# A transformer and Hyena block on one core: the Hyena gates moved from behind four product sums to behind the first of them

## The chip, the cores and the metric

The kernel runs on one core of a Trainium2 chip. The metric is the device time of one execution in microseconds (us), lower is better. Each engine of the core works through its own list of instructions in order and meets the others at semaphores. The engines are named as the profile names them: PE (TensorE, matrix products), DVE (VectorE), ACT (ScalarE), POOL (GpSimd) and SP (which issues DMA transfers here).

## The reference

One block of a first model is followed by the two layers of a second, on 512 tokens of width 1024. Only the Hyena mixer of the last layer bears on this change:

```python
def hyena_mixer(x, w_in, w_short, ..., d_bias, w_o):
    u = dwconv_centred(x @ w_in, w_short)
    v, g1, g2 = jnp.split(u, 3, axis=-1)
    filt = hyena_filters(length, ...)
    z = v.astype(jnp.float32)
    for o, gate in enumerate((g1, g2)):
        k_f = jnp.fft.rfft(two_sided_kernel(filt[:, o, 0], filt[:, o, 1]), n=n, axis=0)
        z_f = jnp.fft.rfft(z, n=n, axis=1)
        y = jnp.fft.irfft(z_f * k_f, n=n, axis=1)[:, :length]
        z = gate.astype(jnp.float32) * (y + d_bias[o].astype(jnp.float32) * z)
    return z.astype(x.dtype) @ w_o
```

Two long convolutions follow each other, each a transform, a product with a filter's spectrum and a transform back, and behind each stands an elementwise product with a gate.

## The kernel before

All matrix products keep float32 accuracy by splitting each operand into a high and a low part and taking three products (lines L491 to L493: high with high, low with high, high with low). So each operand of PE is first rounded (a `..._hi` tile, mostly by ACT) and then has its rest taken (a `..._lo` tile, mostly by DVE, for weights by POOL). Such a triple is called `mm3`.

The Hyena stage works on four halves, numbered 0 to 3: half = 2 * convolution + channel half, each of 512 channels (four tiles of 128). A half goes through two frequency groups f = 0 and 1, so there are eight steps s = 2 * half + f. For each half and step the stages are:

- `turn` (PE, L914): the transposes of the half's four tiles; ACT rounds (`z_hi`, L1401), DVE takes the rest (`z_lo`, L2102).
- `forward` (PE, 24 matmuls of 128x512 with the tables dft_fwd): the transform, into banks 2 to 5 of `ps` (the PSUM accumulator).
- `odd_parts` (ACT, L1408 and L1409) copies two banks, `butterfly` (DVE, L2114 to L2117) forms differences and sums, `plus_cos` and `plus_sin` (DVE, L2123 to L2130) multiply one half of them with the filter's spectrum in `hy_filter`, POOL does the same with the other (L1597 to L1606), ending with semaphores `v_cos` and `v_sin`.
- `sums` (DVE, L2138): four additions or subtractions of DVE's and POOL's products, in the tile called x_residual. The first two wait for `v_cos`, the last two for `v_sin`. ACT's `prod_hi` (L1421) rounds each, `prod_lo` (DVE, L2145) takes the rests.
- `invert` (PE, 48 matmuls of 128x256 a step with the tables dft_inv), both steps of a half one behind the other, into the same banks 2 to 5. The second step gives the semaphore `back` once for each of four banks.
- `gates` (DVE, L2159): four products, each of one bank of `ps` with a gate tile in SBUF; they wait for `back` and for their gate tile (`branch`), and give `gated`.

The stage's input projections (`branches`, 24 tiles: PE's matmuls act_hi with w_hi and so on, ACT L1371, DVE L1919 and L1921) are spread between these in each engine's list. The order of every list is written out by hand; there is no planner. Around the changed places PE's list reads

```python
invert(0, 0); invert(0, 1); forward(1, 1); turn(2, 0); branches(14, 15)
...
invert(2, 0); invert(2, 1); forward(3, 1); branches(22, 24); invert(3, 0); invert(3, 1)
```

`forward(1, 1)` and `forward(3, 1)` write the four banks that the gates read, so each starts with `PE.wait_ge(S.gated, 4 * half)`: PE waits until the four gates of the half before are done. The two places are called the **first** (step 2: `sums(1, 0)` and `gates(0)`) and the **second** (step 6: `sums(3, 0)` and `gates(2)`). A third pair, `sums(2, 0)` and `gates(1)`, is left as it is.

POOL's list has, beside its products, the rests of the weights (`w_lo`, L1501), ACT's the weights' roundings (`w_hi`, L1056). SP loads the next `hy_filter` once `filter_read` and `v_sin` of the step before are given.

Of the kernel before, what the change touches and what calls it, by code (L numbers as in the profile page):

```python
# [12 lines left out]
ALU = mybir.AluOpType  # L13
# [418 lines left out]
def f32(ap):  # L432
    return ap.bitcast(F32)
# [596 lines left out]
def product_slot(B, s):  # L1030

    half, f = divmod(s, 2)
    return B.ZS[half] if f else (B.YH[:, 0], B.YL[:, 0])
# [625 lines left out]
def vector_program(VE, B, S):  # L1659
# [426 lines left out]
    def hyena():  # L2086
        def branches(low, high):
            for m in range(low, high):
                VE.wait_ge(S.branch_mid, m + 1)
                conv_taps(B.U[:, m, :], branch_bank(m), "hy_short", 3 * m).then_inc(S.branch, 1)  # L2090
# [36 lines left out]
        def plus_sin():  # L2127
            own.mark(VE.tensor_tensor(X[:, 0, :], X[:, 0, :], B.KS[:, 2, :], ALU.mult))
            after(own.mark(VE.tensor_tensor(X[:, 1, :], X[:, 1, :], B.KS[:, 0, :], ALU.mult)))  # L2129
            VE.tensor_tensor(X[:, 0, :], X[:, 0, :], X[:, 1, :], ALU.add).then_inc(S.filter_read, 1)  # L2130

        def sums(half, f):
            s = 2 * half + f
            VE.wait_ge(S.filter_read, s + 1)
            for dst, x1, x2, op, v in ((1, 4, 6, ALU.add, S.v_cos), (5, 4, 6, ALU.subtract, S.v_cos),
                                       (3, 0, 2, ALU.add, S.v_sin), (7, 0, 2, ALU.subtract, S.v_sin)):
                VE.wait_ge(v, s + 1)
                VE.tensor_tensor(X[:, dst, :], X[:, x1, :], X[:, x2, :], op).then_inc(S.prod, 1)  # L2138

        def prod_lo(half, f):  # L2140
            s = 2 * half + f
            high, low = product_slot(B, s)
            for i, (part, dst) in enumerate(PRODUCT_SUMS):
                VE.wait_ge(S.prod_hi, 4 * s + i + 1)
                VE.tensor_tensor(low[:, part, :], X[:, dst, :], f32(high[:, part, :]),  # L2145
                                 ALU.subtract).then_inc(S.prod_lo, 1)
# [5 lines left out]
        def gate(half, m):  # L2152

            order, n = divmod(half, 2)
            view = lambda ap: ap.rearrange("p (t two) -> p two t", two=2)
            y = ps[:, 2 + m, :].rearrange("p (two t) -> p two t", two=2)
            VE.wait_ge(S.back, 4 * half + m + 1)
            VE.wait_ge(S.branch, 8 * (order + 1) + 4 * n + m + 1)
            VE.tensor_tensor(view(B.U[:, 4 * n + m, :]), y, view(B.U[:, 8 * (order + 1) + 4 * n + m, :]),  # L2159
                             ALU.mult).then_inc(S.gated, 1)  # L2160

        def gates(half):
            for m in range(4):
                gate(half, m)
# [10 lines left out]
        branches(7, 8)  # L2175
        plus_sin()
        sums(0, 0)
        branches(8, 9)
        prod_lo(0, 0)
# [5 lines left out]
        plus_sin()  # L2185
        branches(10, 11)
        sums(0, 1)
        branches(11, 12)
        prod_lo(0, 1)
        butterfly(1, 0)  # L2190
        plus_cos(1, 0)
        plus_sin()
        branches(12, 13)
        sums(1, 0)
        gates(0)
        prod_lo(1, 0)
        branches(13, 14)
        butterfly(1, 1)
# [26 lines left out]
        plus_cos(3, 0)  # L2225
        branches(20, 21)
        plus_sin()
        sums(3, 0)
        gates(2)
        prod_lo(3, 0)  # L2230
        branches(21, 22)
        butterfly(3, 1)
# [21 lines left out]
    ffn(1, 2)  # L2254
    norm(3)
    hyena()
    norm(4)
    ffn(2, 4)
# [305 lines left out]
```

## Time and profile before

| | |
|---|---|
| runs shown | 1900.65, 1901.1 and 1894.98 us, median 1900.65 |
| the profiled execution | 1900.18 us |
| its span in the trace | 1898.9 us |
| PE, DVE, ACT, POOL busy | 94%, 53%, 33%, 41% of the span |

The profiled execution's own time is 1.3 us longer than its span, and 0.5 us below the median. A time inside the trace is counted from the start of the span. In a row of a timeline a merged group shows its first start and the time to its last end.

### The profile page before, as it was taken

What the parts mean: (1) busy time and instruction counts of PE and PEld (TensorE: products, weight loads), DVE (VectorE), ACT (ScalarE), POOL (GpSimd) and SP (SyncE); (2) the same over time, 40 slices, a digit from 0 to 9 for tenths busy, and PEclk for the clock granted to TensorE, in tenths of its full rate; (3) what the DMA queues carried; (4) which work ended last, traced back from release to release, by engine and by line L of the source; (5) the groups of instructions that cost most, each with busy time, mean ns of one, the idle gap of its engine ahead of it and who ended that gap; (6) DMA issues with size and microseconds to landing.
All of it is one profiled execution on the core that took longest, in us unless ns stands there. A gap on an engine that the chain in (4) does not pass through costs nothing.

```text
span 1898.9 us, 19648 instructions
## 1 busy us (share of the span) xinstructions
PE 1777.0 (94%) x7796; PEld 1422.0 (75%) x7796; DVE 1004.4 (53%) x1378; ACT 630.2 (33%) x889; POOL 784.3 (41%) x364
## 2 busy tenths in 40 slices
PE   3688999999999899999999999998988999999997
PEld 1555888888877666778888888777877788888785
DVE  7887643341244757374444313588997564444124
ACT  1333322222134545153333222532332343333222
POOL 3554344444443211234444444355663434444442
PEclk9798999999999999999999999999998999999998
DMA  8662523223231211122223222522222222332322
GB/s 304 234 253 89 179 99 100 94 94 100 91 105 56 67 35 33 49 85 89 91 98 101 91 98 94 184 89 89 78 100 67 97 71 99 100 98 91 100 89 78
DMA packets 54342, 197.45 MB, mean 104 GB/s; under 512 B 6216, under 2 KB 6664, under 8 KB 52393
## 3 DMA queue, kind: packets, MB, share of 16 engines
q1 hardware_dynamic: 52584, 190.05, 29.8%
q10 hardware_dynamic: 1666, 6.14, 1.0%
q8 instruction: 62, 1.02, 0.2%
q14 instruction: 30, 0.25, 0.0%
HBM read 183.58 MB, written 12.58 MB: 103 GB/s over the span
## 4 chain that ended last, share of the span: by engine, by line
PE 78%; DVE 14%; issue 2%; ACT 2%; DMA 2%; POOL 1%; SPq 0%; DVEq 0%; ACTq 0%
PE ps L491 25%; PE ps L492 24%; PE ps L493 24%; DVE x_residual L2138 1%; DVE mod_ring L1686 1%; PE ps L864 1%; PE ps L524 1%; POOL w_lo L1501 1%; DVE x_tokens L1686 1%; DMA n_values<-in_hy_fw_out 1%; DVE x_residual L2129 1%; DVE n_values L1844 1%; PE ps L638 1%; POOL filter_taps_lo L1528 1%; DVE x_residual L2125 1%
## 5 line engine op out<-in xcount | busy, mean ns | idle before, releaser
L1501 POOL TENSOR_TENSOR w_lo<-w_raw,w_hi 128x1024 fp32r<-128x1024 f32 x244 | 596.6, 2446 | 850.6 <-ACT w_hi L1056 850.6
L491 PE MATMUL ps<-act_hi,w_hi 128*128 128x512 f32 x1348 | 531.5, 394 | 19.2 <-POOL w_lo L1501 7.9
L492 PE MATMUL ps<-act_lo,w_hi 128*128 128x512 f32 x1348 | 527.9, 392 | 0.0
L493 PE MATMUL ps<-act_hi,w_lo 128*128 128x512 f32 x1348 | 527.7, 391 | 0.0
L1056 ACT ACTIVATE w_hi<-w_raw 128x1024 fp32r<-128x1024 f32 x248 | 262.8, 1060 | 786.1 <-PE ps L493 781.7
L491 PEld LDWEIGHTS ps<-act_hi,w_hi 128*128 128x128 f32 x1348 | 254.6, 189 | 78.0 <-POOL w_lo L1501 7.8
L493 PEld LDWEIGHTS ps<-act_hi,w_lo 128*128 128x128 f32 x1348 | 254.9, 189 | 53.8
L492 PEld LDWEIGHTS ps<-act_lo,w_hi 128*128 128x128 f32 x1348 | 255.0, 189 | 53.0 <-issue 0.7
L491 PE MATMUL ps<-f_hidden_hi,w_hi 128*128 128x512 f32 x528 | 208.7, 395 | 1.9 <-POOL w_lo L1501 1.9
L492 PE MATMUL ps<-f_hidden_lo,w_hi 128*128 128x512 f32 x528 | 206.5, 391 | 0.0
L493 PE MATMUL ps<-f_hidden_hi,w_lo 128*128 128x512 f32 x528 | 206.3, 391 | 0.0
L1873 DVE SCALAR_TENSOR_TENSOR x_residual<-ps,x_residual 128x512 f32<-128x512 f32 x32 | 22.0, 690 | 199.9 <-PE ps L493 199.9
L491 PEld LDWEIGHTS ps<-f_hidden_hi,w_hi 128*128 128x128 f32 x528 | 99.2, 188 | 24.7 <-POOL w_lo L1501 2.7
L493 PEld LDWEIGHTS ps<-f_hidden_hi,w_lo 128*128 128x128 f32 x528 | 99.1, 188 | 22.4
L492 PEld LDWEIGHTS ps<-f_hidden_lo,w_hi 128*128 128x128 f32 x528 | 99.2, 188 | 21.8 <-issue 0.7
L1919 DVE SCALAR_TENSOR_TENSOR f_gate<-ps,params,f_gate 128x511 f32<-128x511 f32 x44 | 33.0, 750 | 154.3 <-ACT f_gate L1221 154.3
L1949 DVE TENSOR_TENSOR f_hidden_lo<-f_hidden,f_hidden_hi 128x512 fp32r<-128x512 f32 x66 | 94.6, 1433 | 2.3
L1940 DVE TENSOR_TENSOR f_hidden<-f_gate,ps 128x512 f32<-128x512 f32 x22 | 15.1, 687 | 134.3 <-PE ps L493 130.7
L1528 POOL TENSOR_TENSOR filter_taps_lo<-filter_taps,filter_taps_hi 128x512 fp32r<-128x512 f32 x32 | 49.1, 1562 | 58.2 <-ACT filter_taps_hi L1082 58.2
L1919 DVE SCALAR_TENSOR_TENSOR f_value<-ps,params,f_value 128x511 f32<-128x511 f32 x44 | 33.0, 750 | 60.5 <-ACT f_value L1213 60.5
L1224 ACT ACTIVATE f_gate<-f_gate 128x512 f32<-128x512 f32 x44 | 27.8, 632 | 71.9 <-DVE f_gate L1921 71.9
L1873 DVE SCALAR_TENSOR_TENSOR x_residual<-ps,mod_x,x_residual 128x512 f32<-128x512 f32 x8 | 6.0, 751 | 82.3 <-PE ps L493 82.3
(269 smaller groups left out, 2494.2 us busy)
## 6 DMA issues: line engine op xcount, KB each, us to landing
w_raw<-in_w_stream SPq DMA_DIRECT2D x258, 512.0 KB, 3.7
mod_ring<-in_mod_t SPq DMA_DIRECT2D x23, 512.0 KB, 6.4
x_tokens<-in_mod_t SPq DMA_DIRECT2D x17, 512.0 KB, 6.3
spectra<-filter_spectra SPq DMA_DIRECT2D x16, 512.0 KB, 3.6
hy_filter<-spectra SPq DMA_DIRECT2D x8, 1024.0 KB, 4.9
mod_ring_late<-in_mod_t SPq DMA_DIRECT2D x8, 512.0 KB, 4.9
x_residual<-in_xT ACTq DMA_DIRECT2D x8, 256.0 KB, 7.3
x_tokens<-in_x_tokens SPq DMA_DIRECT2D x1, 2048.0 KB, 7.7
```

The lines of the kernel that those rows point to most:

```text
L491: PE.matmul(o, lh, rh, start=start, stop=False, **kw)
L492: PE.matmul(o, lh, rl, start=False, stop=False, **kw)
L493: return PE.matmul(o, ll, rh, start=False, stop=stop, **kw)
L524: PE.matmul(ps[:, q, :], B.hidn[:, q * P:(q + 1) * P], B.fsd[:, kind, order, n * 512:(n + 1) * 512], start=True, stop=True).then_inc(S.tap ...
L1056: SC.activation(B.weights(c)[0], B.WR[:, c % 2, :], ACT.Copy).then_inc(S.w_hi, 1)
L1224: SC.activation(B.CG[:, u, :], B.CG[:, u, :], ACT.Silu).then_inc(S.gate, 1)
L1501: GP.tensor_tensor(low, B.WR[:, c % 2, :], f32(high), ALU.subtract).then_inc(S.w_lo, 1)
L1528: GP.tensor_tensor(B.fll[:, q, :], B.flt[:, q, :], f32(B.flh[:, q, :]), ALU.subtract).then_inc(S.flt_lo, 1)
L1686: VE.tensor_tensor_reduce(out=src, in0=src, in1=B.c_row[:, :], scale=1.0, scalar=0.0, op0=ALU.mult, op1=ALU.add, accum_out=B.MOD[:, m:m + ...
L1873: return VE.scalar_tensor_tensor(out=X[:, m, :], in0=ps[:, banks[m], :], scalar=1.0 if factor is None else factor[:, m:m + 1], in1=X[:, m, :],
L1919: after(own.mark(VE.scalar_tensor_tensor(out=dst[:, 1:T], in0=ps[:, bank, 0:T - 1], scalar=B.par(name, k), in1=dst[:, 1:T], op0=ALU.mult, ...
L1949: VE.tensor_tensor(B.HL[:, j, :], B.HF[:, u, :], f32(B.HH[:, j, :]), ALU.subtract).then_inc(S.hidden_lo, 1)
```

## The change

`sums` takes a range. At the first and the second place DVE now does one sum, the four gates, and then the other three sums. Nothing is added or removed, and no other engine's list changes.

```diff
-        def sums(half, f):
+        def sums(half, f, low=0, high=4):
             s = 2 * half + f
             VE.wait_ge(S.filter_read, s + 1)
             for dst, x1, x2, op, v in ((1, 4, 6, ALU.add, S.v_cos), (5, 4, 6, ALU.subtract, S.v_cos),
-                                       (3, 0, 2, ALU.add, S.v_sin), (7, 0, 2, ALU.subtract, S.v_sin)):
+                                       (3, 0, 2, ALU.add, S.v_sin), (7, 0, 2, ALU.subtract, S.v_sin))[low:high]:
                 VE.wait_ge(v, s + 1)
                 VE.tensor_tensor(X[:, dst, :], X[:, x1, :], X[:, x2, :], op).then_inc(S.prod, 1)
...
         branches(12, 13)
-        sums(1, 0)
+        sums(1, 0, 0, 1)
         gates(0)
+        sums(1, 0, 1, 4)
         prod_lo(1, 0)
...
         plus_sin()
-        sums(3, 0)
+        sums(3, 0, 0, 1)
         gates(2)
+        sums(3, 0, 1, 4)
         prod_lo(3, 0)
```

DVE's list at the first place, before (-) and after (+); L2138 are the sums, L2159 the gates, L2145 the rests of the products, L1919 and L1921 a branch:

```order
 L1919 SCALAR_TENSOR_TENSOR hy_branches<-ps,params,hy_branches 128x511
 L1921 SCALAR_TENSOR_TENSOR hy_branches<-ps,params,hy_branches 128x511
-L2138 TENSOR_TENSOR x_residual<-x_residual 128x512 x4
+L2138 TENSOR_TENSOR x_residual<-x_residual 128x512
 L2159 TENSOR_TENSOR hy_branches<-ps,hy_branches 128x2x256 x4
+L2138 TENSOR_TENSOR x_residual<-x_residual 128x512 x3
 L2145 TENSOR_TENSOR hy_product_lo<-x_residual,hy_product_hi 128x512 x4
 L1919 SCALAR_TENSOR_TENSOR hy_branches<-ps,params,hy_branches 128x511
```

Three sums moved from ahead of the gates to behind them; the rests of the products still come last.

DVE's list at the second place, where `plus_sin` (L2129, L2130) stands directly ahead of the sums:

```order
 L2129 TENSOR_TENSOR x_residual<-x_residual,hy_filter 128x512
 L2130 TENSOR_TENSOR x_residual<-x_residual 128x512
-L2138 TENSOR_TENSOR x_residual<-x_residual 128x512 x4
+L2138 TENSOR_TENSOR x_residual<-x_residual 128x512
 L2159 TENSOR_TENSOR hy_branches<-ps,hy_branches 128x2x256 x4
+L2138 TENSOR_TENSOR x_residual<-x_residual 128x512 x3
 L2145 TENSOR_TENSOR hy_product_lo<-x_residual,hy_product_hi 128x512 x4
 L1919 SCALAR_TENSOR_TENSOR hy_branches<-ps,params,hy_branches 128x511
```

The same three instructions moved here.

## Rows read from the trace of the kernel before

**Rows 1.** Timelines by engine, first place: start us, us, engine, line, operation, idle before

```profile
1314.52 3.53 DVE L2138 TENSOR_TENSOR x_residual<-x_residual 128x512 f32<-128x512 f32 x4
1317.97 2.47 DVE L2159 TENSOR_TENSOR hy_branches<-ps,hy_branches 128x512 f32<-128x512 f32 x4
...
1323.55 0.75 DVE L1921 SCALAR_TENSOR_TENSOR hy_branches<-ps,params,hy_branches 128x511 f32<-128x511 f32 x1
1329.68 0.69 DVE L2114 TENSOR_TENSOR x_residual<-ps,hy_odd 128x512 f32<-128x512 f32 x1 [5.39 <-ACT hy_odd L1409]
...
1316.44 2.27 ACT L1421 ACTIVATE hy_product_hi<-x_residual 128x512 fp32r<-128x512 f32 x4 [9.93 <-PE ps L493]
...
1314.40 1.29 POOL L1606 TENSOR_TENSOR x_residual<-x_residual 128x512 f32<-128x512 f32 x1
...
1320.59 0.77 PE L491 MATMUL ps<-hy_turned_hi,dft_fwd_hi 128*128 128x512 f32 x1 [4.25 <-DVE hy_branches L2159]
...
1328.37 1.11 PE L914 MATMUL ps<-identity,hy_branches 128*128 128x128 f32 x8
```

**Rows 2.** Timeline of DVE, first place, the first sum alone

```profile
1314.52 1.72 DVE L2138 TENSOR_TENSOR x_residual<-x_residual 128x512 f32<-128x512 f32 x1
```

**Rows 3.** Timelines by engine, second place

```profile
1421.30 2.47 DVE L2159 TENSOR_TENSOR hy_branches<-ps,hy_branches 128x512 f32<-128x512 f32 x4
...
1426.87 0.75 DVE L1921 SCALAR_TENSOR_TENSOR hy_branches<-ps,params,hy_branches 128x511 f32<-128x511 f32 x1
1432.55 0.69 DVE L2114 TENSOR_TENSOR x_residual<-ps,hy_odd 128x512 f32<-128x512 f32 x1 [4.93 <-ACT hy_odd L1409]
...
1418.70 0.63 ACT L1421 ACTIVATE hy_product_hi<-x_residual 128x512 fp32r<-128x512 f32 x1 [9.93 <-PE ps L493]
...
1416.80 2.82 POOL L1501 TENSOR_TENSOR w_lo<-w_raw,w_hi 128x1024 fp32r<-128x1024 f32 x1
...
1423.91 0.77 PE L491 MATMUL ps<-hy_turned_hi,dft_fwd_hi 128*128 128x512 f32 x1 [5.31 <-DVE hy_branches L2159]
...
1431.23 0.39 PE L491 MATMUL ps<-act_hi,w_hi 128*128 128x512 f32 x1
```

**Rows 4.** Timeline of DVE, second place, the first and second sum alone

```profile
1415.72 1.67 DVE L2138 TENSOR_TENSOR x_residual<-x_residual 128x512 f32<-128x512 f32 x1
...
1417.31 2.86 DVE L2138 TENSOR_TENSOR x_residual<-x_residual 128x512 f32<-128x512 f32 x1
```

**Rows 5.** Timeline of PE: the next waits behind each place

```profile
1344.02 0.50 PE L491 MATMUL ps<-hy_product_hi,dft_fwd_hi 128*128 128x512 f32 x1 [2.67 <-DVE hy_product_lo L2102]
...
1349.59 0.39 PE L491 MATMUL ps<-act_hi,w_hi 128*128 128x512 f32 x1
...
1453.57 0.58 PE L491 MATMUL ps<-dft_inv_hi,hy_turned_hi 128*128 128x256 f32 x1 [5.53 <-DVE hy_turned_lo L2145]
```

**Rows 6.** Busy time by stretch: stretch, us, PE, PEld, DVE, ACT, POOL, granted clock, DMA, GB/s

```profile
1344.00:1418.50 74.50, 74.48 (x424) 65.48 (x424) 69.78 (x78) 22.24 (x34) 44.70 (x25) 1.00 0.25 87
1318.40:1318.80 0.40, 0.00 (x0) 0.00 (x0) 0.40 (x2) 0.31 (x1) 0.00 (x0) 0.63 0.92 389
1325.20:1325.60 0.40, 0.40 (x2) 0.32 (x2) 0.00 (x0) 0.00 (x0) 0.00 (x0) 0.84 0.00 0
1420.60:1421.00 0.40, 0.00 (x0) 0.00 (x0) 0.40 (x2) 0.40 (x2) 0.00 (x0) 0.88 1.13 451
```

**Rows 7.** Timelines of DVE and POOL: a DVE operation that reads ps beside POOL

```profile
1332.09 1.27 DVE L2102 TENSOR_TENSOR hy_product_lo<-ps,hy_product_hi 128x512 fp32r<-128x512 f32 x2
...
1332.31 1.30 POOL L1598 TENSOR_TENSOR x_residual<-x_residual,hy_filter 128x512 f32<-128x512 f32 x1
```

**Rows 8.** The filter's loads and the sums over the kernel: ns min/median/max, first and last start

```profile
L2355 SPq DMA_DIRECT2D hy_filter<-spectra x8: 326/326/344, 1222.3 to 1416.9; - x8
...
DMA to landing us min/median/max: 4.7/4.9/6.2
...
L2138 DVE TENSOR_TENSOR x_residual<-x_residual x32: 676/681/2887, 1263.8 to 1450.4; 128x512 f32<-128x512 f32 x32
```

## The prediction, on record before the changed kernel ran

> **What bounds the kernel now.** I read the waits of PE first: PE is busy for 94% of the span, so only a time in which it stands still, or runs at a low clock, can be won. In that view the gates (L2159) have two waits, in the Hyena stage. The timelines of the two places give them: 4.25 us ahead of the transform at 1320.59 [rows 1] and 5.31 us ahead of the one at 1423.91 [rows 3], 9.56 us together. The reader is to see that both rows name L2159 as the releaser: PE starts 0.15 us after the last gate ends at 1317.97 + 2.47 = 1320.44, and 0.14 us after 1421.30 + 2.47 = 1423.77.
>
> Then I asked whether the gates could be earlier. They need the banks of the inverse transform, and ACT, which waits for the same matmuls, starts at 1316.44 and at 1418.70 [rows 1, 3]. So all four banks were there about 4 and 5 us before PE went on. What held the gates is DVE's own order: four sums stand ahead of them.
>
> Last I read the granted clock. It fell in both waits: the stretch 1318.40 to 1318.80 has 0.63 and that of 1420.60 to 1421.00 has 0.88 [rows 6], mixtures of 1.00 and 0.50, so it fell from 2.4 to 1.2 GHz near 1318.5 and 1420.9, some 2.1 and 2.3 us after PE had stopped. At the first place it was back near 1325.3 (0.84 in 1325.20 to 1325.60 [rows 6]), 6.8 us after the fall. That makes the transforms long: 24 matmuls from 1320.59 to 1328.37 are 7.78 us [rows 1], from 1423.91 to 1431.23 7.32 us [rows 3], while the same 24 behind a wait of 2.67 us took 1349.59 - 1344.02 = 5.57 us [rows 5].
>
> **The change, first place.** The first sum starts at 1314.52 and takes 1.72 us, to 1316.24 [rows 2]. POOL is at work from 1314.40 for 1.29 us [rows 1], and 1315.69 plus about 0.55 is where the sum ends: it looks as if it waited for POOL. The shortest sum in the kernel takes 0.68 [rows 8]. The other three end at 1314.52 + 3.53 = 1318.05 [rows 1], 0.60 each. These three leave the path to the gates. The gates then end at 1318.05 - 1.81 = 1316.24 plus the 2.39 us they took behind the sums (1318.05 to 1320.44), 1318.63. The fourth would start near 1318.0, well behind the banks at 1316.4, so no new wait. PE starts near 1318.78, 1.81 us earlier, after a wait of 2.44 us.
>
> What follows hangs on the clock. If it stays high, the transform takes 5.57 instead of 7.78, 2.21 less, and the place gives 1.81 + 2.21 = 4.02 us. But at this very place the clock fell 2.1 us into the wait. If it falls there again at 1318.5 and comes back 6.8 us later, PE works at half rate from 1318.78 to 1325.3, 6.5 us against 4.7 now, and does 0.9 us less work in that time: 1.81 - 0.9 = 0.9 us is left. The longest wait without a fall is 2.67 us [rows 5], the shortest with one 4.25, and 2.44 is below both, but the fall came inside 2.1. I take the middle, 2.5 us.
>
> **Second place.** The first sum runs from 1415.72 to 1417.39 and the second from 1417.31 for 2.86 to 1420.17 [rows 4]; POOL's weight rest (L1501) runs from 1416.80 to 1419.62 [rows 3], and 0.55 later the second sum ends. So again a sum seems to wait out POOL. The gates now take its turn: 1417.39 plus 2.39 is 1419.78, if they do not wait for POOL. The fourth would start near 1419.1, behind the last bank at about 1418.65. PE starts at 1419.92 instead of 1423.91, 3.99 us earlier, after a wait of 1.32 us, far shorter than any in which the clock fell. So the transform takes 5.57 instead of 7.32, 1.75 less. Together 5.74 us. The second sum comes to stand at 1419.7, when POOL has just finished, so it need not wait either.
>
> That the gates do not wait for POOL rests on this: they read one operand from ps, and two operations of that kind (L2102) took 1.27 us as a pair, 0.6 each, while POOL was at work from 1332.31 on [rows 7]. The Trainium skill, "GPSIMD Engine Reference", section "Key points", says the two engines contend where a DVE instruction has two SBUF inputs (or is in a two-port mode): the sums have two, the gates one. [...]
>
> **What is late now.** Three sums, their roundings on ACT, their rests and one branch stand behind the gates. At the first place DVE's total is the same: sums done at 1318.63 + 1.81 = 1320.44, rests from there as before, ready with the branch at 1323.55 + 0.75 = 1324.30 [rows 1]. ACT's last rounding, some 0.6 us behind the last sum, ends at 1321.1, before the fourth rest at about 1322.2. The butterfly, next on DVE, waits for ACT's copies behind the transform. Now that is 1329.68, after 5.39 us of idle DVE [rows 1]. With the full gain it is 1325.7, so 1.4 us of slack remain. At the second place DVE was done at 1427.62 [rows 3]; the sums now end near 1421.6, 2.1 us earlier than the 1423.7 at which sums and gates ended, so DVE is free near 1425.5, against a butterfly at 1432.55 - 5.74 = 1426.8: slack 1.3. The filter for the next step isn't touched: its load waits for `filter_read` and `v_sin`, both ahead of the sums; the last is issued at 1416.9 and lands 4.9 us later [rows 8], at 1421.8.
>
> **Does it reach the end?** Behind the first place PE next waits at 1344.02 for DVE (L2102) [rows 5], which stands behind the butterfly in DVE's list, so it moves by the same amount. From there to 1418.5 PE is busy for 74.48 of 74.50 us [rows 6]; the gain is handed on in full. Behind the second place PE waits again at 1453.57, for 5.53 us, for the rests of the last step [rows 5], which also hang on the butterfly at 1432.55; both ends of that wait move together, and its length and its clock fall stay. After it follow the output projection and the feed-forward part, where PE sets the pace and the weights are fetched as it frees slots. I cost all of that at nothing.
>
> **The sum.** 2.5 + 5.7 = 8.2 us, with 0.9 + 5.7 = 6.6 and 4.0 + 5.7 = 9.8 for the ends. Against the profiled execution: 1900.2 - 8.2 = 1892.0 us. The median is 0.5 higher. No change and a change can be told apart at about 0.3%, 5.7 us, here: 1894.95 from the median.
>
> **Rivals.**
> - *The gates wait for POOL at the second place.* Then the first starts when the weight rest is done at 1419.62 and the four end near 1422.1; PE gains 1.7 us, and the wait of 3.5 us may still let the clock fall. With 0.9 to 4.0 of the first place, and up to 1.75 for the clock, that gives 3 to 7 us, near 1895.5. For it: the sums' 2.86 us. Against: L2102 [rows 7].
> - *The clock falls in both waits as now.* Then the idle time alone is won, 1.81 + 3.99 = 5.8 less 0.9 for a longer low stretch at the first place: 4.9 us, 1895.3. For it: the fall at 2.1 us; against it, for the second place, the wait of 1.3 us.
> - *The gain is taken back later*, by a butterfly that has to wait for DVE (slack 1.3 us) or POOL and DVE meeting otherwise in the serial chain behind it; one more meeting costs up to 2.86 - 0.68 = 2.2 us. With one or two of them 1894 to 1896.
> - *Slower.* The same meetings, but many: from the butterfly to the next sums DVE does seven SBUF operations one behind the other with POOL beside it. To end 5.7 us above the median 14 us would have to be lost, seven new meetings of 2.2 us each in two such chains; below four of them it is still a gain. POOL's work in the chains starts from the same butterfly and from PE's matmuls, which move along, so I see nothing that makes so many. About 1906.
> - *The change does nothing*, because PE in truth waits for something else that ends with the gates: 1900. The waits of 0.15 us behind the last gate at both places speak against it.
>
> **Chances.** The forecast (both places win, 6.6 to 9.8 us) 0.68; gates held by POOL 0.09; clock falls in both 0.06; taken back in part 0.12; nothing 0.03; slower 0.02. Of the forecast nearly all is beyond 5.7 us, 0.67; of the three partial cases (0.27) about 0.12 are. So faster 0.79, within 0.3% 0.18, slower 0.03. The range takes in the full 9.8 us and the partial cases to 4.5 us; since one of the three runs before lay 5.2 us below the profiled one, I allow some 3 us more on the low side: 1887.5 to 1896.
>
> **What would show it.** Right: PE's waits on L2159 shrink to about 2.4 and 1.3 us; the transform behind the second takes about 5.6 us with a granted clock of 1.00; the first sum keeps its 1.7 us, and the second at the second place takes 0.7, not 2.9; DVE still idles about a microsecond or more ahead of both butterflies; the waits of 2.67 and 5.53 us keep their length. Wrong: gates over 0.7 us each beside L1501; a wait of PE on the products that was not there; a butterfly released by DVE's own list; longer operations in L2123 to L2130; or a PE stretch after 1470 that grows.

## The result and the profile after

| | before | changed |
|---|---|---|
| median | 1895.89 us (20 runs, 1887.31 to 1901.1) | 1887.08 us (20 runs, 1882.6 to 1894.51) |
| profiled execution, its span | 1900.18, 1898.9 us | 1892.42, 1891.1 us |

The ratio is 0.9955, with a 95% interval of 0.9942 to 0.9969: 8.5 us less, 5.9 to 11.0. A gain of 8.2 us was forecast. The changed kernel's profiled execution took 1892.42 us, where 1892.0 was forecast from the profiled execution before. But the median lies at 1887.08, 0.4 us under the range of 1887.5 to 1896. The three runs shown ahead of the prediction had a median of 1900.65; twenty of the same kernel have 1895.89.

The waits of PE, changed kernel (engine, line, waited for, us in total, times, longest):

```profile
PE ps L491 <- DVE hy_turned_lo L2145: 5.5, 1, 5.5
PE ps L491 <- DVE hy_branches L2159: 3.7, 2, 2.5
PE ps L491 <- DVE hy_product_lo L2102: 2.6, 1, 2.6
```

The two waits for the gates were 9.56 us together [rows 1, 3], now 3.7; those for L2102 and L2145 keep their 2.7 and 5.5 [rows 5]. The timelines of the changed kernel, engine by engine (start us, us, engine, line, operation, idle before), first place and then second:

```profile
1314.88 1.72 DVE L2138 TENSOR_TENSOR x_residual<-x_residual 128x512 f32<-128x512 f32 x1
1316.53 2.47 DVE L2159 TENSOR_TENSOR hy_branches<-ps,hy_branches 128x512 f32<-128x512 f32 x4
1318.92 1.88 DVE L2138 TENSOR_TENSOR x_residual<-x_residual 128x512 f32<-128x512 f32 x3
...
1327.65 0.69 DVE L2114 TENSOR_TENSOR x_residual<-ps,hy_odd 128x512 f32<-128x512 f32 x1 [3.00 <-ACT hy_odd L1409]
...
1319.14 0.47 PE L491 MATMUL ps<-hy_turned_hi,dft_fwd_hi 128*128 128x512 f32 x1 [2.46 <-DVE hy_branches L2159]
1341.98 0.50 PE L491 MATMUL ps<-hy_product_hi,dft_fwd_hi 128*128 128x512 f32 x1 [2.65 <-DVE hy_product_lo L2102]
...
1413.64 1.67 DVE L2138 TENSOR_TENSOR x_residual<-x_residual 128x512 f32<-128x512 f32 x1
1415.23 2.47 DVE L2159 TENSOR_TENSOR hy_branches<-ps,hy_branches 128x512 f32<-128x512 f32 x4
1417.62 1.88 DVE L2138 TENSOR_TENSOR x_residual<-x_residual 128x512 f32<-128x512 f32 x3
...
1424.68 0.69 DVE L2114 TENSOR_TENSOR x_residual<-ps,hy_odd 128x512 f32<-128x512 f32 x1 [1.33 <-ACT hy_odd L1409]
...
1414.71 2.84 POOL L1501 TENSOR_TENSOR w_lo<-w_raw,w_hi 128x1024 fp32r<-128x1024 f32 x1
...
1417.84 0.47 PE L491 MATMUL ps<-hy_turned_hi,dft_fwd_hi 128*128 128x512 f32 x1 [1.29 <-DVE hy_branches L2159]
1423.37 0.39 PE L491 MATMUL ps<-act_hi,w_hi 128*128 128x512 f32 x1
...
1445.67 0.58 PE L491 MATMUL ps<-dft_inv_hi,hy_turned_hi 128*128 128x256 f32 x1 [5.51 <-DVE hy_turned_lo L2145]
```

The waits are 2.46 and 1.29 us (forecast 2.44 and 1.32). At the second place the gates run beside POOL's L1501 and take their 2.47 us; the sums behind them take 1.88 for three, where before one alone took 2.86 beside POOL [rows 4]. DVE idles 3.00 and 1.33 us ahead of the butterflies. The transform behind the second place takes 1423.37 - 1417.84 = 5.53 us (7.32 before). The clock shows in the busy times by stretch (us, PE, PEld, DVE, ACT, POOL, granted clock, DMA, GB/s) of the changed kernel:

```profile
1316.80:1319.10 2.30, 0.00 (x0) 0.00 (x0) 2.30 (x5) 0.61 (x1) 0.00 (x0) 1.00 0.77 246
1319.20:1326.00 6.80, 6.80 (x23) 5.41 (x24) 5.42 (x9) 1.84 (x3) 0.00 (x0) 0.75 0.16 66
...
1417.80:1423.40 5.60, 5.56 (x25) 4.65 (x26) 5.52 (x9) 1.84 (x3) 0.00 (x0) 1.00 0.45 181
```

The granted clock is a mean: 1.00 is 2.4 GHz, 0.50 would be 1.2 GHz throughout. At the first place the clock did not fall in the wait; it fell after PE had started again, and 0.75 over 6.8 us means 3.4 us at the low level, where the kernel before had 6.8 us [rows 6]. At the second place it stayed at 2.4 GHz.

To see where time went, I cut each trace in three at PE's first start on the first half's transposes (L914) and at its start on the last inverse transform (1453.57 before [rows 5], 1445.67 now). The first cut, for the kernel before and the changed one, in each one's list of the instructions on the tile `identity` (count, ns min/median/max, first and last start):

```profile
L914 PE MATMUL ps<-identity,hy_branches x64: 270/283/384, 1231.1 to 1385.0; 128*128 128x128 f32 x64
```

```profile
L914 PE MATMUL ps<-identity,hy_branches x64: 270/283/417, 1231.5 to 1382.9; 128*128 128x128 f32 x64
```

So the three parts are 1231.1, 222.5 and 445.3 us before, 1231.5, 214.2 and 445.4 us now. The middle part, which holds the change, lost 8.3 us; the other two parts are within 0.4 us of what they were.

### The profile page after: what moved, and what is told of

Same layout as the page of the kernel before. It is cut to its first block, busy times and chain, and to the rows that moved or that the text cites. A ratio compares the mean times of both kernels' runs of the same rounds, so it can differ in the third digit from the quotient of the medians.

```text
span 1891.1 us, 19650 instructions
## 1 busy us (share of the span) xinstructions
PE 1775.0 (94%) x7796; PEld 1420.2 (75%) x7796; DVE 1001.1 (53%) x1378; ACT 630.5 (33%) x889; POOL 784.6 (41%) x364
## 4 chain that ended last, share of the span: by engine, by line
PE 78%; DVE 13%; issue 2%; POOL 2%; ACT 2%; DMA 2%; SPq 0%; DVEq 0%; ACTq 0%
PE ps L491 25%; PE ps L493 25%; PE ps L492 24%; DVE mod_ring L1686 1%; POOL filter_taps_lo L1528 1%; PE ps L864 1%; DVE x_residual L2138 1%; POOL w_lo L1501 1%; DVE x_residual L2129 1%; DMA n_values<-in_hy_fw_out 1%; DVE n_values L1844 1%; PE ps L638 1%; DMA mod_ring<-in_mod_t 1%; DVE x_tokens L1686 1%; DVE x_residual L2125 1%
## 5 line engine op out<-in xcount | busy, mean ns | idle before, releaser
L1501 POOL TENSOR_TENSOR w_lo<-w_raw,w_hi 128x1024 fp32r<-128x1024 f32 x244 | 597.4, 2449 | 850.9 <-ACT w_hi L1056 850.9
L1919 DVE SCALAR_TENSOR_TENSOR f_gate<-ps,params,f_gate 128x511 f32<-128x511 f32 x44 | 33.0, 750 | 154.3 <-ACT f_gate L1221 154.3
L1919 DVE SCALAR_TENSOR_TENSOR f_value<-ps,params,f_value 128x511 f32<-128x511 f32 x44 | 33.0, 750 | 60.5 <-ACT f_value L1213 60.5
```

The lines of the kernel that those rows point to most:

```text
L1501: GP.tensor_tensor(low, B.WR[:, c % 2, :], f32(high), ALU.subtract).then_inc(S.w_lo, 1)
L1919: after(own.mark(VE.scalar_tensor_tensor(out=dst[:, 1:T], in0=ps[:, bank, 0:T - 1], scalar=B.par(name, k), in1=dst[:, 1:T], op0=ALU.mult, ...
```

## The experiments

Two questions were open: whether each step of the sum is the cause it was taken for, and why the level was 5 us off. All ratios are to runs of the kernel before on the same chip.

**Each place alone.** In `e1_first` the second place is as before, in `e2_second` the first:

```diff
         branches(12, 13)
-        sums(1, 0, 0, 1)
+        sums(1, 0)
         gates(0)
-        sums(1, 0, 1, 4)
```

(this is `e2_second`; `e1_first` does the same to `sums(3, 0)`).

> Only the first place is changed (one sum, gates(0), three sums); the second is as before. Theory: three sums of 0.60 us leave the path there, so PE's wait on L2159 is 2.45 us at the first place and stays 5.3 at the second; 0.9 to 4.0 us below the kernel before, in the trace about 2.4 between PE's start at the first place and its start at the second. Rival (the two places share one gain, the rest is absorbed): 8 us or 0.

> Only the second place is changed. Theory: wait 4.25 us at the first place, 1.3 at the second; the transform behind the second takes 5.6 us instead of 7.3; 5.7 us below the kernel before. Rival (a clock fall stays or moves behind the wait): 4.0 us. With the first place alone it adds up to the 8.1 to 8.3 us of the changed kernel's trace.

First alone: 1893.83 us, 0.9989 (0.9971 to 1.0006). Second alone: 1890.88, 0.9974 (0.9958 to 0.9989). The medians hardly resolve 2 us; the traces do. PE's waits on L2159 are 2.43 and 5.28 us in the first kernel, 4.23 and 1.31 in the second, each as expected. The middle part is 220.6 us in the first (1.9 less than before) and 216.8 in the second (5.7 less); they add up to 7.6 of 8.3. Busy times by stretch of `e1_first`, and below them one of the kernel before:

```profile
1310.70:1316.50 5.80, 5.80 (x27) 4.84 (x28) 5.45 (x9) 1.91 (x4) 0.00 (x0) 1.00 0.18 76
1331.90:1341.90 10.00, 10.00 (x37) 8.04 (x38) 9.79 (x15) 3.53 (x6) 2.29 (x2) 0.83 0.44 160
1413.19:1424.19 11.00, 11.00 (x37) 8.87 (x38) 5.27 (x9) 1.09 (x2) 0.24 (x1) 0.75 0.00 0
```

```profile
1423.91:1434.91 11.00, 11.00 (x41) 8.96 (x42) 6.03 (x10) 1.09 (x2) 0.99 (x1) 0.83 0.00 0
```

The first place gave what was expected of it: from the first turn to PE's start at the second place `e1_first` takes 190.2 us, against 192.8 before, 2.6 less where 2.4 was expected. That is 1.8 us of wait, 2.2 of a transform at 1.00, and 1.4 given back behind the unchanged wait of 2.7 us, where the clock was now low. The missing 0.7 us lies behind the second place, where nothing was changed: there the wait is as long as before, but more of the low clock falls into work (0.75 over 11 us, against 0.83), and PE takes 30.4 us from there to the last inverse transform instead of 29.7.

**None and two sums ahead.** The change has one sum ahead of the gates, the kernel before four.

```diff
-        sums(1, 0, 0, 1)
         gates(0)
-        sums(1, 0, 1, 4)
+        sums(1, 0)
```

(`e3_gates_ahead`, at both places, and once more as `e10_gates_ahead_again`; `e9_two_sums_ahead` has the ranges 0 to 2 and 2 to 4.)

> At both places the four gates go ahead of all four sums. Theory: the gates then wait only for the banks of the inverse transform. First place: the last gate ends about 0.8 us behind PE, so PE's wait is 0.9 instead of 2.46 us and no clock fall comes, 1.5 plus 1.7 us; second place 0.8 instead of 1.29 us, 0.5 us. Together 3.7 us below the changed kernel, 12 below before. Rival 1: the first sum was free, since DVE now idles for a bank ahead of the fourth gate and the butterflies then wait for DVE itself (slack 0.3 us at the first place by my sum, 1.3 at the second): 1 to 2 us. Rival 2: ACT's roundings come later and the last step's products with them: no gain.

> The kernel with the gates ahead of all sums once more, beside the next one. Median near 1883.5; from the turn of the first half to the last inverse transform 210 to 212 us, from there to the end 445.3.

> Two sums ahead of the gates at both places instead of one. Theory (a sum that meets POOL waits until POOL's instruction ends, a gate does not): at the first place POOL is done, so the second sum costs 0.6 us and PE's wait is 3.1 us; at the second place the second sum meets POOL's weight rest and takes 2.9 us, so PE's wait there is 1.3 + 2.8 = 4.1 us, though one instruction of 0.68 us was added. Rival (every sum is worth 0.6 us): 3.1 and 1.9 us.

With none ahead: 1882.99 us, 0.9929 (0.9907 to 0.9952), and again 1885.4, 0.9941 (0.9927 to 0.9955). The middle part is 212.0 and 212.1 us, 2.2 less than in the changed kernel, not 3.7: both waits are 0.88 us, as expected, but in both executions the clock fell behind the next wait of 2.7 us, which gave 1.4 back. The second run's median missed by 2 us on the level. Rival 1 did not decide: DVE still idled 0.78 and 0.77 us ahead of the butterflies. PE's rows at both places in the first of the two:

```profile
1311.05 0.47 PE L491 MATMUL ps<-hy_turned_hi,dft_fwd_hi 128*128 128x512 f32 x1 [0.88 <-DVE hy_branches L2159]
...
1409.13 0.47 PE L491 MATMUL ps<-hy_turned_hi,dft_fwd_hi 128*128 128x512 f32 x1 [0.88 <-DVE hy_branches L2159]
```

With two ahead: 1895.67, 0.999 (0.9976 to 1.0003), so nearly the whole gain is gone with one sum. Its timelines at the second place say why:

```profile
1414.91 4.45 DVE L2138 TENSOR_TENSOR x_residual<-x_residual 128x512 f32<-128x512 f32 x2
1419.29 2.47 DVE L2159 TENSOR_TENSOR hy_branches<-ps,hy_branches 128x512 f32<-128x512 f32 x4
...
1415.99 2.82 POOL L1501 TENSOR_TENSOR w_lo<-w_raw,w_hi 128x1024 fp32r<-128x1024 f32 x1
...
1421.90 0.77 PE L491 MATMUL ps<-hy_turned_hi,dft_fwd_hi 128*128 128x512 f32 x1 [4.14 <-DVE hy_branches L2159]
```

POOL's instruction ends at 1418.81 and the second sum at 1419.36. The wait is 4.14 us, as the theory said, against 1.9 by the rival; at the first place, where POOL is done, it is 3.06. So of the 4.0 us by which the change shortened this wait, about half (2.86 us less the 0.6 of a sum of its own) is not the sums' own time but a meeting with POOL that the gates do not have. The middle part of this kernel is only 0.9 us shorter than before, though its two waits together are 2.4 us shorter (7.2 against 9.6): the stretches behind them took about 0.8 us longer each, again with more of the low clock in work (0.74 over the 11 us behind the second place, against 0.83 before).

**PE kept busy.** Matmuls into a bank that nobody reads, ahead of two waits:

```diff
+        def keep_busy(n):
+            for _ in range(n):
+                PE.matmul(ps[:, 7, :], B.FH[:, 0, :], B.ZS[0][0][:, 0, :], start=True, stop=True)
...
+                if half == 1:
+                    keep_busy(8)
                 PE.wait_ge(S.gated, 4 * half)
...
+            if s == 7:
+                keep_busy(20)
             PE.wait_ge(S.prod_lo, 4 * s + 4)
```

> The changed kernel, with matmuls that nothing reads put into two of PE's waits: 8 of 128x512 ahead of the wait for the gates at the first place, 20 ahead of the last inverse transform (the wait of 5.5 us). Output unchanged. Theory: the low clock behind these waits is the waits' own cost, so both stretches stay at a granted clock of 1.00 and 1.7 and 2.4 us are won, 4 us below the changed kernel. Rival: the clock falls wherever it falls in a run for other reasons, or what PE gains there it loses to DVE at the next wait: 0 to 1 us.

1884.34 us, 0.9945 (0.9925 to 0.9965). The middle part is 212.5 us, 1.7 less than in the changed kernel, and the last part 444.2 instead of 445.4. In its busy times by stretch the idle before and the work behind the last wait read

```profile
1429.00:1434.50 5.50, 4.75 (x22) 3.60 (x20) 5.50 (x7) 3.42 (x7) 1.50 (x1) 1.00 0.01 1
1434.60:1440.00 5.40, 5.28 (x44) 5.29 (x45) 5.26 (x10) 1.25 (x3) 0.00 (x0) 1.00 0.67 227
```

where the changed kernel has a low clock behind that wait in both its traces. Of the changed kernel the same place reads

```profile
1445.67:1457.67 12.00, 12.00 (x68) 11.23 (x69) 8.92 (x14) 2.81 (x5) 0.00 (x0) 0.84 0.66 219
```

Over the 12 us behind the last wait the granted clock is 0.75 to 0.84 in all ten traces without such matmuls and 1.00 in all three with them (this one and the two below). So the low clock there comes from PE's standing still. The first place is not shown in the same way: this trace had no fall there, but neither had the changed kernel in its second execution, without any such matmuls. So whether the matmuls made the 1.7 us in the middle part is not shown. In sum 2.9 of the expected 4 us appear in the trace, and the median is 2.7 us below that of the changed kernel.

**Both together.** `e5_best`, and once more `e11_best_again` on the same chip as `e10_gates_ahead_again`: the gates ahead of all sums, 20 such matmuls ahead of the last inverse transform and 8 ahead of the wait of 2.7 us (`keep_busy` now also takes the bank and the operand that it reads). The part for that wait:

```diff
...
+            if s == 4:
+                PE.wait_ge(S.minus_part, 2 * s)
+                PE.wait_ge(S.plus_part, 2 * s)
+                keep_busy(8, 2, AH[:, 0, :])
             PE.wait_ge(S.z_lo, 4 * half + 4)
```

> Gates ahead of all four sums at both places, and matmuls that nothing reads ahead of two of PE's waits: 8 ahead of the wait of 2.7 us for the transform of step 4, 20 ahead of the last inverse transform. Output unchanged. Theory: the gain of the gates and that of the clock add up: no low clock from the first place to the end of the last inverse transform, 3.7 us of the gates and 1.6 to 2 of the last transform below the changed kernel, and 1.7 more in executions in which the clock would have fallen behind the 2.7 us wait: median near 1880.5. Rival: PE's gain at the transform of step 4 is lost again at DVE, 3.7 alone: 1883.

> The kernel with gates ahead and PE kept busy once more, on the same chip as the one before it. By its first trace it should be 3.4 us faster than that one (210.7 + 443.2 against 212.0 + 445.3 us behind the turn of the first half), median near 1880.5. If matmuls that nothing reads cost something elsewhere: no difference.

1882.84 us, 0.9929 (0.9907 to 0.9952), and 1883.22, 0.9917 (0.9898 to 0.9937). The middle parts are 210.7 and 210.7 us, the last ones 443.2 and 443.7: 3 us less than with the gates alone in each pair of traces. The medians, of six runs each, show 0.2 us (on two different chips) and 2.2 (on the same one), and both lie over the expected 1880.5, by 2.3 and 2.7 us. The first sits on the rival's 1883, but the rival's reason did not occur: PE's wait of 2.7 us is 0.8 in both traces and the transform behind it starts no later. This version is 5 to 6 us below the changed kernel in the parts that it touches (653.9 and 654.4 against 659.6), and 4 us in its medians. Whether the 8 matmuls keep the clock up is left open: no fall came behind them in two traces, but none came in six of the eleven without them either.

**The third pair**, which the change leaves:

```diff
-        sums(2, 0)
+        sums(2, 0, 0, 1)
         gates(1)
+        sums(2, 0, 1, 4)
```

> The changed kernel, with gates(1) behind the first sum of step 4 too (the pair that was left). Theory: PE doesn't wait for these gates, 74.48 of 74.50 us busy there, so nothing: the trace from 1231 to the last inverse transform keeps its 214 us. Rival (each earlier gate is worth its 1.8 us): 1.8 less.

1887.04 us, 0.9951 (0.9932 to 0.997), against the changed kernel's 0.9955. Its middle part has 215.5 us, 1.3 more; that lies behind the wait of 2.7 us, where the clock was low in this execution (0.83 over 10.2 us). In this trace it was low behind the first place too, the only one of the thirteen with both. Earlier gates are worth nothing where PE does not wait for them.

**The same kernels again**, one profiled execution each, not altered:

> The changed kernel once more, unaltered. Its time will differ from 1892.4 us by several us. Theory: the difference lies in code that the change does not touch, ahead of the Hyena stage, and is made of periods of low clock of 3.4 or 6.8 us at PE's waits there, 1.7 us of time for each 3.4 in which PE works, and of a few waits that differ; from the turn of the first half to the last inverse transform it keeps 214 us within 2. Rival: the difference lies in the changed stretch, or spreads evenly over the span.

> The kernel before once more, unaltered. Theory: anywhere from 1887 to 1901 us, with its difference to 1900.2 ahead of the Hyena stage; 222 us within 2 from the turn of the first half to the last inverse transform. Rival: as for the changed kernel.

They took 1884.08 and 1894.27 us. The parts of all thirteen traces, in us:

| kernel | to the first turn | to the last inverse | to the end |
|---|---|---|---|
| before, twice | 1231.1, 1225.1 | 222.5, 222.5 | 445.3, 445.4 |
| two sums ahead | 1230.8 | 221.6 | 445.7 |
| first place alone | 1223.0 | 220.6 | 445.6 |
| second place alone | 1226.4 | 216.8 | 445.5 |
| changed, twice | 1231.5, 1223.1 | 214.2, 214.0 | 445.4, 445.7 |
| changed, third pair too | 1225.4 | 215.5 | 445.4 |
| gates ahead, twice | 1225.0, 1230.4 | 212.0, 212.1 | 445.3, 445.4 |
| changed, PE kept busy | 1222.2 | 212.5 | 444.2 |
| gates ahead and busy, twice | 1227.7, 1218.8 | 210.7, 210.7 | 443.2, 443.7 |

The first column is code that is the same in all thirteen, and it spreads over 12.7 us; the other two repeat within 0.5 us for the same kernel. The whole difference of 8.3 us between the changed kernel's two spans is there. For its parts I take a pair that differs by 8.0 us in this code, the kernel before and the changed kernel's second execution. Three pieces of the 8.0 us, in the attention stage, in the busy times by stretch of the one and then of the other:

```profile
586.00:596.00 10.00, 10.00 (x50) 8.49 (x49) 0.65 (x2) 2.79 (x5) 3.35 (x2) 0.83 0.23 81
...
703.30:720.80 17.50, 16.63 (x62) 12.47 (x62) 9.66 (x12) 5.79 (x10) 4.67 (x2) 0.90 0.27 90
783.20:829.30 46.10, 45.35 (x190) 35.74 (x190) 24.81 (x38) 13.13 (x18) 21.35 (x10) 0.93 0.30 93
```

```profile
583.00:593.00 10.00, 10.00 (x61) 8.77 (x60) 0.65 (x2) 3.19 (x6) 3.36 (x2) 1.00 0.21 75
...
699.80:715.70 15.90, 15.03 (x62) 11.43 (x62) 7.65 (x12) 5.89 (x10) 4.92 (x2) 1.00 0.31 99
778.10:822.20 44.10, 42.70 (x189) 33.41 (x189) 25.04 (x38) 13.35 (x18) 21.43 (x10) 1.00 0.30 95
```

Read the clock (third number from the end) beside the length: the same 62 matmuls take 17.5 us at 0.90 and 15.9 at 1.00, the next stretch 46.1 at 0.93 and 44.1 at 1.00, and in the first pair 10 us hold 50 matmuls at 0.83 and 61 at 1.00. These are 1.6, 2.0 and, by the next common row, 1.6 us, together 5.2 of the 8.0 between 1231.1 and 1223.1. Waits early in the kernel that differ from one execution to the next make another 1.8 (the same matmul starts at 184.39 in the one and at 182.62 in the other). Over the changed kernel's twenty runs the six longest spans (1891.1 to 1893.2 us) have a mean clock of 0.974 to 0.976, the five shortest (1881.2 to 1883.0) 0.981 or 0.982. So the spread goes with how often the clock falls in unchanged code; over the twenty runs that is a correlation, and a part of the spread is not the clock. That PE kept busy in that code would narrow it was not tried.

## Why the prediction was right and where it was wrong

- **What held the gates.** Right. With none, one, two and four sums ahead PE's wait at the first place is 0.88, 2.46, 3.06 and 4.25 us, at the second 0.88, 1.29, 4.14 and 5.31.
- **First place, 1.81 us of wait and 2.5 with the clock.** The wait lost 1.8 us (from the first turn PE starts after 87.6 us instead of 89.5), and up to the end of the next wait 2.4. The time is right, the way to it was luck. The prediction had two cases, 0.9 and 4.0, and took the middle without a mechanism that gives it. What came was neither: the clock did fall, but later than forecast and for 3.4 us instead of 6.8, so the transform and what follows gave 0.6 us. In the changed kernel's second execution the transform ran at 1.00 and gave 2.2, and the clock fell one wait later, behind the 2.7 us, and took back 1.5: 2.6 us in all, near 2.5 again by another way.
- **Behind which waits the clock falls.** The prediction compared waits: "The longest wait without a fall is 2.67 us [rows 5], the shortest with one 4.25". That holds for the Hyena stage alone. Ahead of the Hyena stage, in the same trace, the clock fell behind shorter waits, as these two waits and the stretches behind them show (kernel before):

```profile
605.47:607.82 2.35, 0.00 (x1) 0.01 (x1) 1.96 (x4) 2.35 (x4) 0.00 (x0) 1.00 0.01 3
607.82:612.82 5.00, 5.00 (x15) 3.97 (x16) 0.01 (x1) 0.00 (x0) 3.35 (x2) 0.66 0.11 20
...
700.30:703.29 2.99, 0.00 (x1) 0.00 (x1) 1.70 (x3) 1.94 (x3) 2.41 (x2) 1.00 0.00 0
703.29:709.00 5.71, 5.71 (x16) 4.09 (x17) 0.87 (x2) 1.54 (x2) 2.80 (x2) 0.70 0.53 181
```

These rows were there to be read ahead of the prediction. They say that a wait of 2.44 us, and the unchanged one of 2.67 us, may or may not be followed by a low clock, which is what the runs then showed.
- **Second place, 3.99 and 1.75 us.** From PE's start behind the wait of 2.7 us to its start on the last inverse transform the changed trace lost 5.9 us against 5.74 forecast: 4.0 up to the second transform, 1.8 behind it. The gates did not wait for POOL: four of them took 2.47 us beside L1501, where one sum had taken 2.86 [rows 4]. The Trainium skill, "GPSIMD Engine Reference", section "Key points", has POOL contend with DVE instructions that have two SBUF inputs. The trace agrees: the sums have two, the gates one.
- **What is late next, and whether it reaches the end.** Right: slack of 3.00 and 1.33 us was left (1.4 and 1.3 forecast; the first is longer because its transform was slower), the waits of 2.7 and 5.5 us kept their length, the last part its 445.4.
- **The step that failed** is the last: "Against the profiled execution: 1900.2 - 8.2 = 1892.0 us", with "some 3 us more on the low side". The term that was mis-sized is the base. The profiled execution, and two of the three runs shown, were at the upper end of a kernel whose median over twenty runs is 1895.89, so the base with the prediction's own 0.5 us was 4.8 us too high for a median; from 1895.89 the same 8.2 us lead to 1887.7. The allowance for this was 3 us below, and the range ended 0.4 us above the measured 1887.08. The prediction noted a run 5.2 us below the profiled one and did not ask what such a difference is made of. The profile had a sign of it, though not that this execution was a long one: a mean clock of 0.972, and a clock row under full speed in stretches that the argument never entered. The low stretches read here cost 1.4 to 2.0 us each, and their number changes from run to run.
- **The rivals.** Gates held by POOL, nothing, and slower are excluded by the traces. A clock fall in both waits did not come. A gain given back later did come, in a form that was not listed and not in the profiled execution: the clock falls behind the next unchanged wait (1.4 to 1.5 us, in five of the thirteen traces, one of them the changed kernel's second).

## What to carry to other kernels

Where an engine waits for the last of a row of instructions, look at what it needs of them and put the rest behind; then count for each moved instruction not its shortest time but the one it has beside the other engine at that point, since here one sum of 0.68 us took 2.86. A forecast of a median needs the level as well as the change: if the granted clock is below full speed in code that is not touched, the shown runs are draws from a spread, and the range must hold it. Compare traces by parts between common instructions: parts of the same kernel repeated within 0.5 us, where the intervals from 6 to 20 runs reached 2.6 to 4.3 us to each side. Two executions are few even so: the third pair's 1.3 us more was a fall of the clock, not the change.

## What the runs showed of the hardware

- The sums that met a running POOL instruction ended 0.55 us behind its end (1.72 and 2.86 us, and 4.45 for two), against 0.6 to 0.7 us alone; the gates, with one operand in ps, did not (2.47 us for four).
- The length of a wait alone does not say whether the clock falls. Behind waits of 2.6 to 2.7 us it stayed at 2.4 GHz in one execution of the changed kernel and fell in the other; in the changed kernel's profile it fell even behind 2.04 us ahead of 1274.89 (granted clock 0.83 over the 10 us from 1273), but that cost nothing, since PE waited for DVE behind it.
- Eight idle-time matmuls cost PE nothing at its next start: the wait row shrinks (from 2.46 to 0.49 us) and the release comes at the same place in DVE's list; PE starts 87.6 us after the first turn with them and without.
